# Encoder block on eight cores: first GLU unit on consecutive tokens, weight expansion and angles dealt over units, other-token loads and second deviation later

## The chip, the cores and the metric

One Trainium2 chip, eight cores, one launch. Every core runs the same program on its own data: two cores share a sequence of the batch, each owns every second block of 128 tokens (2,048 tokens) and computes keys and values of the other 2,048 ("other tokens") as well. The metric is device time in microseconds of the slowest core. An execution is given by the median over runs, and one further execution is profiled.

## The reference, cut to what matters

```python
proj = jnp.einsum('bsd,de->bse', h, w_in[l])
q, k, v, glu, gates = jnp.split(proj, SPLIT_POINTS, axis=-1)
q = apply_rope(q.reshape(B, S, N_HEADS, 2, HEAD_DIM), cos, sin)
k = apply_rope(k.reshape(B, S, N_HEADS, 2, HEAD_DIM), cos, sin)
...
lam = exp(sum(lambda_q1 * lambda_k1)) - exp(sum(lambda_q2 * lambda_k2)) + lam_init
att = chunk_causal_diff_attention(q, k, v, lam)
...
ga, gb = jnp.split(glu + b_glu[l], 2, axis=-1)
u = ga * jax.nn.sigmoid(gb)
u = causal_depthwise_conv(u, dw_kernel[l], dw_bias[l])        # 31 taps
u = jax.nn.silu(layer_norm(u, conv_ln_g[l], conv_ln_b[l]))
conv = jnp.einsum('bsc,cd->bsd', u, w_pw2[l]) + b_pw2[l]
...
mixed = jnp.einsum('bsd,de->bse', g_att * att + g_conv * conv, w_out[l])
h = layer_norm(DEEPNORM_ALPHA * h + mixed, ln1_g[l], ln1_b[l])
ff = squared-ReLU MLP of h;  h = layer_norm(DEEPNORM_ALPHA * h + ff, ...)
```

Width 1,024, eight heads, 4,096 tokens a sequence, four sequences.

## The kernel before

Five instruction streams are written out by hand, one per engine, and meet at semaphores. Stages: sixteen GLU and convolution units, 32 projection units of head 0, the pointwise stage, the attention of eight heads (with the projections of the next head between its batches), then the MLP in four token groups. The change lies ahead of the attention.

**GLU units.** Unit u (0 to 15) takes one half of the tokens (hf) and one group of 128 channels (c). `step(u)` gives hf 0, 1, 0, 1 for units 0-3, 4-7, 8-11, 12-15, with c 0-3 twice, then 4-7 twice. On TensorE `glu` (L741) makes three groups of matmuls: t = 0 and t = 1 with 512 tokens each (16 matmuls each, value and gate parts), t = 2 with the 256 halo tokens (`xh`). `phase_tokens` takes the tokens of a group strided, so that each covers half of the phases of all eight blocks; unit 0 therefore needs both loads of its half, `xo_bf` 0 and 1. PSUM holds two groups: group g waits until VectorE has finished group g-2 (`s_u`). ScalarE takes the sigmoid (L1032), VectorE multiplies into `ust` (L1263) and masks the first column (L1270).

**Shuffle and convolution.** SP's queue writes `ust` to DRAM (`ud`, L398) and reads it back shuffled (`U2`, L403), one after the other, and between units gathers the results the same way (`zd` L411, `cm` L416). TensorE's `conv` (L756), 40 matmuls, follows three units later: conv(u-3) behind glu(u), then `stats(u-4)` (L767, L771). conv(13) and conv(14) follow unit 15, conv(15) follows projection units 0 to 3. Its stationary operand `Wm` is the tap weights `dwl` expanded by a mask: `taps(c)` on VectorE (L1245), two instructions of 2,560 elements back to back, behind units 0 to 3 and 8 to 11. `bias` (L1279) empties the convolution, POOL's `squares` (L559) follow, four buffers `Wm` serve.

**Tables.** At the very start VectorE makes the rotary angles (12 operations on 1,024 elements, L1205 to L1224), ScalarE the sine tables (L1038) and the exponentials of lambda (L1041).

**Projection units.** Unit u: TensorE eight matmuls (L837), ScalarE copies the value part (L1058), VectorE multiplies with cosine and sine (L1367, L1368), POOL combines (L613, L614). From unit 8 on four PSUM banks turn. Units 0 to 7 use own tokens, 8 to 15 the other tokens of loads `xn` 0 and 1, 16 to 31 alternate with loads 2 and 3; TensorE waits for `d_xn` at units 8, 12, 16 and 24.

**Layer norm of the convolution.** Per half: `norm` (mean, variance), ScalarE's `root`, `split` into three bf16 parts, TensorE's `spread` (L789) broadcasts them to PSUM, ScalarE copies them to `bmean` and `brstd` (L1054). Then, per group n of 32, POOL `center` (L567), VectorE `scale` (L1319), ScalarE `silu` (L1070), and TensorE `pw2` (L808), 32 outputs of eight matmuls, emptied by `pointwise` (L1076). The second half's copies come behind pointwise(7), since `bmean` and `brstd` are still in use; centres 0 to 10 lie between the projection units.

**POOL's queue** issues all casting loads, in this order: first GLU weights, `xo_bf` 0 and 1, halo 0, second weights, constants, tap weights (L542), weights 2 and 3, `xo_bf` 2 and 3, halo 1. Later: `wqkv` 0 and 1 at step 12, `xn` 0 at step 14 (L582), `xn` 1 and 2 behind step 15, `wpw` (L648) behind the last squares, `xn` 3 behind rope 7.

Of the kernel before, what the change touches and what calls it, by code (L numbers as in the profile page):

```python
# [127 lines left out]
def declare(nc, es):  # L128
# [26 lines left out]
    class Region:  # L155
# [90 lines left out]

    k.xh = [xh0, Region(turn_at).put("xh1", [128, KC, 256], BF16)]
# [77 lines left out]
        "s_cst s_ang s_trig s_lam s_lexp s_consts "  # L325
# [59 lines left out]
def program_sp(k):  # L385
# [21 lines left out]
    def gather(m):  # L407
# [6 lines left out]
        if hf:  # L414
            sp.wait_ge(s["s_wm"], c + 2)
# [118 lines left out]
def program_pool(k, units, slots):  # L534
# [3 lines left out]
    load_xt(k, 1)  # L538
    load_xh(k, 0)
    load_wgl(k, 1)  # L540
# [20 lines left out]
    def center(n):  # L561
        tg, c = n // KC, n % KC
        po.wait_ge(s["d_cr"], 16 * (8 if tg // 2 else 6))
        po.wait_ge(s["s_bc"], 2 * (tg // 2) + 1)
        if n >= NT:
            po.wait_ge(s["s_z"], n - NT + 1)
        po.tensor_tensor(out=in_blocks(k.t1[n % NT][:, :]), in0=raw_cut(k, n), in1=by_block(k.bmean[:, :], tg % 2),  # L567
                         op=ALU.subtract).then_inc(s["s_t0"], 1)
# [27 lines left out]
    load_xn(1)  # L596
    load_xn(2)
# [49 lines left out]
    po.wait_ge(s["s_conv"], 32)  # L647
    po.dma_start(out=k.wpw[:, :, :], in_=k.w_pw2[:, :].rearrange("(k p) n -> p k n", p=128)).then_inc(s["d_wpw"], 16)  # L648
# [5 lines left out]
    load_xn(3)  # L654
    center(2)
# [62 lines left out]
def program_pe(k, units, slots):  # L718
# [3 lines left out]
    def glu(u):  # L722
        hf, c = step(u)
        pe.wait_ge(s["d_wgl%d" % (c % NG)], 16 * (c // NG + 1))
        for t in range(3):
            g = 3 * u + t
            n = 256 if t == 2 else 512
            if c == 0 and t == 0:
                pe.wait_ge(s["d_xt%d" % (2 * hf)], 16)
                pe.wait_ge(s["d_xt%d" % (2 * hf + 1)], 16)  # L730
# [4 lines left out]
            for part in range(2):  # L735
                for kk in range(KC):
                    rhs = k.xh[hf][:, kk, :] if t == 2 else phase_tokens(k, kk, hf, t)
                    bank = P8[:, 2 * part + g % 2, 0:n]
                    if t < 2:
# [5 lines left out]
    def conv(u):  # L745
        hf, c = step(u)
        pe.wait_ge(s["s_wm"], c + 1)
# [188 lines left out]
    for u in units[8:NB]:  # L936
# [3 lines left out]
        if u.u == 18:  # L940
# [79 lines left out]
def program_act(k, units, slots):  # L1020
# [14 lines left out]
    def tables():  # L1035
        for i, dst in enumerate((k.sinT, k.cosT)):
            ac.wait_ge(s["s_ang"], i + 1)
            ac.activation(out=dst[:, :, :], in_=k.ang2[:, :, :], func=AF.Sin, bias=0.0,  # L1038
                          scale=1.0).then_inc(s["s_trig"], 1)
        ac.wait_ge(s["s_lam"], 1)  # L1040
# [8 lines left out]
    def spread(hf, i):  # L1049
        ac.wait_ge(s["s_spread"], 2 * hf + i + 1)  # L1050
        if hf:
            ac.wait_ge(s["s_t1" if i else "s_t0"], 16)
        dst = k.brstd if i else k.bmean
        ac.copy(out=dst[:, :].rearrange("p (b n) -> p b n", b=2), in_=P8[:, 2 * hf * i:2 * hf * i + 2, :]).then_inc(s["s_bc"], 1)  # L1054
# [25 lines left out]
    tables()  # L1080
    for u in range(2 * KC):
        gate(u)
    root(0)
# [22 lines left out]
    spread(1, 0)  # L1106
    spread(1, 1)
# [38 lines left out]

    waiting = []
# [45 lines left out]
def program_dve(k, units, slots):  # L1193
# [5 lines left out]
    def tables():  # L1199
        ve.wait_ge(s["s_cst"], 1)  # L1200
        own.mark(ve.tensor_copy(out=k.posf[:, :], in_=k.posi[:, :]))
        c1 = 6.28125
        c2 = 2 * PI - c1
        own.hold()
        own.mark(ve.tensor_tensor(out=k.ang[:, :, :], in0=k.posf[:, :].unsqueeze(2).broadcast_to([128, NB, 32]),  # L1205
                                  in1=k.invf[:, :].unsqueeze(1).to_broadcast([128, NB, 32]), op=ALU.mult))
        for i in range(2):
            if i == 1:
                own.mark(ve.tensor_scalar(out=k.ang[:, :, :], in0=k.ang[:, :, :], scalar1=0.5 * PI, scalar2=None, op0=ALU.add))
            own.hold()  # L1210
            own.mark(ve.tensor_scalar(out=k.angi[:, :, :], in0=k.ang[:, :, :], scalar1=1.0 / (2 * PI), scalar2=None,
                                      op0=ALU.mult))
            own.hold()
            own.mark(ve.tensor_copy(out=k.angn[:, :, :], in_=k.angi[:, :, :]))
            own.hold()
            if i == 1:
                ve.wait_ge(s["s_trig"], 1)
            own.mark(ve.scalar_tensor_tensor(out=k.ang2[:, :, :], in0=k.angn[:, :, :], scalar=-c1, in1=k.ang[:, :, :],
# [462 lines left out]
```

## Time and profile before

| | us |
|---|---|
| median of three runs | 1701.71 |
| lowest of them | 1700.52 |
| profiled execution | 1709.5 |
| its span on the slowest core (core 2) | 1708.5 |
| its spans over the eight cores | 1686.2 to 1708.5 |

Busy on core 2: TensorE 1625.3 us (95%), weight loads 1027.9 (60%), VectorE 930.6 (54%), ScalarE 769.5 (45%), POOL 457.2 (27%). Shares over the whole span hide where an engine waits. So the stretch ahead of the attention has to be read from waits and timelines. In such a row the bracket at the end is the idle time of the engine in front of the instruction and what ended it; xN is the number of instructions merged into one row, and two rows of one engine can overlap slightly since ends of matmuls are modelled. A row "DMA to landing" gives the time from issue to landing of the loads of one tile: the shortest, the median and the longest of those issued in the stretch; the last number of an issue row is its median. `PE` is TensorE, `DVE` VectorE, `ACT` ScalarE, `SPq` the issue on SP's queue.

### The profile page before, as it was taken

Reading aid. Unit: us, or ns where it says so; the run is one execution under the profiler, and the core shown is the slowest. Engines: PE = TensorE matmul, PEld = TensorE weight load, DVE = VectorE, ACT = ScalarE, POOL = GpSimd, SP = SyncE. Lnnn points to the kernel's source line nnn. Section 1 sums busy time; section 2 is a strip of 40 time slices with the busy share of each in tenths; the row PEclk is TensorE's granted clock in tenths of the full one; section 3 lists DMA queues with packets and bytes.
Section 4 is the critical chain, followed back from the end, with each engine's and each line's share of the span. In section 5 each row is a group of like instructions: output and inputs, shape, how many; then the busy total and the mean of one; then the engine's idle time right before and its main releaser. Section 6 shows DMA issues by size and latency. Waiting matters only on the chain.

```text
span 1708.5 us, 42668 instructions; the slowest of 8 cores (1686.2 to 1708.5 us)
## 1 busy us (share of the span) xinstructions
PE 1625.3 (95%) x15584; PEld 1027.9 (60%) x15584; DVE 930.6 (54%) x2429; ACT 769.5 (45%) x974; POOL 457.2 (27%) x965
## 2 busy tenths in 40 slices
PE   3999978998999999999999999999999999999997
PEld 1565665457777777777777777766544444444443
DVE  4638355534475655656556565566543472572635
ACT  2111123756666666666666666677531220220210
POOL 2124157523343433434334333321100000000000
PEclk9999987878999999999999999999999999999999
DMA  9754686023252523435224121083545446545441
GB/s 140 139 121 132 119 161 105 1 44 51 42 76 45 104 45 47 78 45 96 54 38 86 21 36 21 17 162 92 189 156 173 171 174 184 184 151 173 172 173 74
DMA packets 154219, 174.70 MB, mean 102 GB/s; under 512 B 120224, under 2 KB 131872, under 8 KB 145184
## 3 DMA queue, kind: packets, MB, share of 16 engines
q1 hardware_dynamic: 131520, 109.34, 24.4%
q0 software_dynamic: 22496, 62.63, 19.5%
q8 instruction: 130, 2.13, 0.5%
q14 instruction: 73, 0.60, 0.1%
HBM read 179.00 MB, written 34.60 MB: 125 GB/s over the span
## 4 chain that ended last, share of the span: by engine, by line
PE 82%; DVE 6%; DMA 5%; issue 4%; ACT 1%; POOL 0%; DVEq 0%; SPq 0%; ACTq 0%; POOLq 0%
PE P L837 16%; PE P L887 13%; PE P L975 13%; PE P L1006 11%; PE P L866 8%; PE P L846 7%; PE P L808 4%; PE P L741 3%; PE P L905 2%; DMA cm<-dwl 2%; DMA zd<-cq 2%; PE P L995 2%; PE P L756 1%; DMA ud<-ust 1%; DVE Wm L1245 1%
## 5 line engine op out<-in xcount | busy, mean ns | idle before, releaser
L1120 ACT ACTIVATE PT<-P 128x1024 bf16<-128x1024 f32 (+1 forms) x576 | 531.0, 974 | 247.2 <-PE P L866 246.1
L887 PE MATMUL P<-VX,PT 128*128 128x129 bf16 x4352 | 310.0, 222 | 11.9 <-DVE PT L1374 5.8
L887 PEld LDWEIGHTS P<-VX,PT 128*128 128x128 bf16 x4352 | 281.3, 99 | 48.6 <-issue 16.7
L837 PE MATMUL P<-wqkv,xo_bf 128*128 128x384 bf16 x1024 | 202.2, 335 | 4.7 <-DVE rb L1368 4.7
L866 PE MATMUL P<-KQ 64*128 64x128 bf16 x4352 | 183.6, 219 | 12.6 <-ACT PT L1120 6.0
L1364 DVE CAST VX<-P 128x128 bf16<-128x128 f32 x224 | 65.1, 291 | 226.0 <-PE P L837 224.1
L613 POOL TENSOR_TENSOR kq<-ra,rb 128x128 bf16<-128x128 f32 (+1 forms) x256 | 109.6, 428 | 246.2 <-DVE rb L1368 239.0
L866 PEld LDWEIGHTS P<-KQ 64*128 64x128 bf16 x4352 | 128.8, 94 | 49.6 <-issue 16.9
L837 PE MATMUL P<-wqkv,xn 128*128 128x256 bf16 x1024 | 146.2, 281 | 1.6 <-DVE rb L1368 1.5
L741 PE MATMUL P<-xo_bf,wgl 128*128 128x512 bf16 x512 | 114.4, 382 | 25.9 <-DMA xo_bf<-xoT 25.9
L837 PEld LDWEIGHTS P<-wqkv,xo_bf 128*128 128x128 bf16 x1024 | 93.1, 99 | 68.6 <-issue 7.7
L846 PE MATMUL P<-xo_bf,wg 128*128 128x512 bf16 x512 | 123.4, 380 | 0.9 <-DVE rb L1368 0.4
L614 POOL TENSOR_TENSOR kq<-rb,ra 128x128 bf16<-128x128 f32 (+1 forms) x256 | 116.4, 455 | 0.0
L837 PEld LDWEIGHTS P<-wqkv,xn 128*128 128x128 bf16 x1024 | 92.1, 100 | 33.7 <-issue 3.2
L1176 ACT ACTIVATE hr<-P 128x512 f32<-128x512 f32 x64 | 38.2, 597 | 162.5 <-PE P L975 156.8
L1525 DVE SCALAR_TENSOR_TENSOR h<-h,P 128x512 f32<-128x512 f32 x32 | 20.1, 683 | 158.8 <-PE P L1006 150.3
L707 POOL DMA_DIRECT2D y<-h x16 | 8.5, 533 | 362.3 <-DVE h L1450 362.3
L620 POOL TENSOR_SCALAR rs<-rs 128x1 f32<-128x1 f32 x128 | 29.9, 234 | 271.4 <-DVE junk L1389 271.3
L741 PEld LDWEIGHTS P<-xo_bf,wgl 128*128 128x128 bf16 x512 | 49.8, 98 | 83.8 <-issue 27.8
L1367 DVE TENSOR_TENSOR ra<-P,cosT 128x256 f32<-128x256 f32 (+1 forms) x256 | 89.2, 348 | 18.2 <-ACT VX L1058 13.0
L975 PE MATMUL P<-h1T,Wb 128*128 128x512 bf16 x448 | 98.0, 379 | 0.0
L1032 ACT ACTIVATE sgb<-P,pv 128x512 f32<-128x512 f32 (+1 forms) x48 | 29.6, 616 | 150.6 <-PE P L741 150.6
(138 smaller groups left out, 2221.2 us busy)
## 6 DMA issues: line engine op xcount, KB each, us to landing
W<-wfb SPq DMA_DIRECT2D x26, 1024.0 KB, 5.3
Wb<-wfb SPq DMA_DIRECT2D x26, 1024.0 KB, 4.8
wfb<-w_ff POOLq DMA_DIRECT2D x16, 1024.0 KB, 8.9
Wc<-wfb SPq DMA_DIRECT2D x12, 1024.0 KB, 4.8
xo<-xown POOLq DMA_DIRECT2D x16, 512.0 KB, 3.6
y<-h POOLq DMA_DIRECT2D x16, 512.0 KB, 4.1
wqkv<-w_qkv POOLq DMA_DIRECT2D x8, 768.0 KB, 8.6
ud<-ust SPq DMA_DIRECT2D x16, 320.0 KB, 4.5
```

The costliest lines, as they stand in the source:

```text
L613: po.tensor_tensor(out=QK[:, :, 0, :], in0=RA[:, cs, 0, :], in1=RB[:, cs, 1, :], op=ALU.subtract)
L614: po.tensor_tensor(out=QK[:, :, 1, :], in0=RB[:, cs, 0, :], in1=RA[:, cs, 1, :], op=ALU.add).then_inc(s["s_qk"], 1)
L741: mm = pe.matmul(bank, k.wgl[c % NG][:, kk, part * 128:(part + 1) * 128], rhs, start=(kk == 0), stop=(kk == KC - 1))
L808: mm = pe.matmul(P8[:, 4 + (o + 2) % 4, :], k.wpw[:, c, dc * 128:(dc + 1) * 128], k.zT[tg % 2][:, c, :], start=(c == 0), stop=(c == KC - 1))
L837: mm = pe.matmul(P8[:, u.bank, c0:384], block_tokens(k, kk, u.i), k.wqkv[u.h % 2][:, kk, c0:384], start=(kk == 0), stop=(kk == KC - 1))
L846: mm = pe.matmul(P8[:, u.bank, :], wg[:, kk, part * 128:(part + 1) * 128], own_tokens(k, kk, u.i // 2), start=(kk == 0), stop=(kk == KC - 1))
L866: mm = pe.matmul(P8[:, 2 * b.buf + c, i * 128:(i + 1) * 128], KQ[64 * c:64 * c + 64, key_block(sl), :], KQ[64 * c:64 * c + 64, 3 * b.j + 1 ...
L887: mm = pe.matmul(P8[:, 4 + b.jj % 2, c * 129:(c + 1) * 129], pt[:, c, i * 128:(i + 1) * 128], k.VX[b.h % 2][:, sl, 0:129], start=(b.first ...
L975: mm = pe.matmul(P8[:, f % 4, :], k.W[q % NW][:, c, (f % 4) * 128:(f % 4 + 1) * 128], k.h1T[:, c, :], start=(c == 0), stop=(c == KC - 1))
L1006: mm = pe.matmul(P8[:, 4 * hf + tbl, :], k.hidT[:, 8 * g8 + fl, tbl * 128:(tbl + 1) * 128], k.W[q % NW][:, fl, :], start=(g8 == 0 and fl = ...
L1120: ac.activation(out=k.PT[b.n % NP][:, :, 0:n], in_=P8[:, 2 * b.buf:2 * b.buf + 2, 0:n], func=AF.Exp, bias=0.0, scale=0.125).then_inc(s["s_ ...
L1367: ve.tensor_tensor(out=RA[:, cs], in0=T, in1=cosb, op=ALU.mult)
```

## The change

Unit 0 takes consecutive tokens (`own_tokens`) in its first two groups, so that each needs one load only; its products are written to `ust` in four cuts. The expansion of tap weights is cut into halves: `behind(u)` issues the first half behind the biases of a unit, `between(u)` the second between the two products of the next one. The angles are dealt out in the same places over units 4 to 8, the sine tables follow gate 8, and the lambdas are computed in front of the attention. On POOL's queue the second GLU weights go ahead of the halo, `xn` 1 and 2 move behind squares 31, `wpw` behind `xn` 3. The second half's mean gets a buffer of its own (`bmean2`), its norm, split and deviation come at projection units 12, 16 and 20 (before 8, 10, 12), its spread at unit 26 (18) with the copy at 27, and the second deviation is read by `scale` straight from PSUM.

```diff
+    k.bmeans = [k.bmean, Region(vx_at - 4160).put("bmean2", [128, 1024], F32)]
...
@@ gather (SP)
         if hf:
-            sp.wait_ge(s["s_wm"], c + 2)
+            sp.wait_ge(s["s_wm"], 2 * c + 4)
...
@@ POOL
     load_xt(k, 1)
+    load_wgl(k, 1)
     load_xh(k, 0)
-    load_wgl(k, 1)
...
         if u == 14:
             load_xn(0)
-    load_xn(1)
-    load_xn(2)
     for e in range(26, 30):
         squares(e)
...
     rope(units[3])
     squares(30)
     squares(31)
-    po.wait_ge(s["s_conv"], 32)
-    po.dma_start(out=k.wpw[:, :, :], ...)
+    load_xn(1)
+    load_xn(2)
     po.wait_ge(s["s_trig"], 2)
     po.memset(k.VX[0][:, :, 128:129], 1.0).then_inc(s["s_ones"], 1)
     center(1)
     for u in units[4:8]:
         rope(u)
     load_xn(3)
+    po.wait_ge(s["s_conv"], 32)
+    po.dma_start(out=k.wpw[:, :, :], ...)
     center(2)
...
@@ glu (TensorE)
-            if c == 0 and t == 0:
-                pe.wait_ge(s["d_xt%d" % (2 * hf)], 16)
-                pe.wait_ge(s["d_xt%d" % (2 * hf + 1)], 16)
+            if u == 0 and t < 2:
+                pe.wait_ge(s["d_xt%d" % t], 16)
+            if u == 4 and t == 0:
+                pe.wait_ge(s["d_xt2"], 16)
+                pe.wait_ge(s["d_xt3"], 16)
...
-                    rhs = k.xh[hf][:, kk, :] if t == 2 else phase_tokens(k, kk, hf, t)
+                    rhs = k.xh[hf][:, kk, :] if t == 2 else phase_tokens(k, kk, hf, t) if u else own_tokens(k, kk, t)
...
@@ conv (TensorE)
-        pe.wait_ge(s["s_wm"], c + 1)
+        pe.wait_ge(s["s_wm"], 2 * c + 2)
...
         whole(u)
-        if u.u == 18:
+        if u.u == 26:
             spread(1, 0)
...
@@ ScalarE
     def spread(hf, i):
         ac.wait_ge(s["s_spread"], 2 * hf + i + 1)
-        if hf:
-            ac.wait_ge(s["s_t1" if i else "s_t0"], 16)
-        dst = k.brstd if i else k.bmean
+        dst = k.brstd if i else k.bmeans[hf]
...
-    tables()
+    ac.wait_ge(s["s_cst"], 1)
     for u in range(2 * KC):
         gate(u)
+        if u == 8:
+            tables()
...
-        if u.u == 9:
+        if u.u == 13:
             root(1)
+        if u.u == 27:
+            spread(1, 0)
...
-    spread(1, 0)
-    spread(1, 1)
     for n in range(16, 32):
         silu(n)
...
+    lambdas()
     waiting = []
...
@@ VectorE
+    def between(u):
+        if 1 <= u <= 4:
+            taps(u - 1, 1)
+        elif 9 <= u <= 12:
+            taps(u - 5, 1)
+        if 5 <= u <= 8:
+            angles(3 * (u - 5) + 2)
+
+    def behind(u):
+        if u < 4:
+            taps(u, 0)
+        elif 8 <= u < 12:
+            taps(u - 4, 0)
+        if 4 <= u < 8:
+            angles(3 * (u - 4))
+            angles(3 * (u - 4) + 1)
...
+            if t == 1:
+                between(u)
             ve.wait_ge(s["s_sig"], g + 1)
+            if u == 0 and t < 2:
+                for j in range(4):
+                    cut = slice(j * 128, (j + 1) * 128)
+                    mm = ve.scalar_tensor_tensor(out=k.ust[0][:, :, 4 * t + j, 4:20], ...)
+                mm.then_inc(s["s_u"], 1)
+                continue
...
@@ scale (VectorE)
-        if n % 16 == 0:
-            ve.wait_ge(s["s_bc"], 2 * (tg // 2) + 2)
+        if n == 0:
+            ve.wait_ge(s["s_bc"], 2)
+        if n == 16:
+            ve.wait_ge(s["s_spread"], 4)
+        rstd = P8[:, 2:4, :].rearrange("p b n -> p (b n)") if tg // 2 else k.brstd[:, :]
...
-    tables()
+    vectors()
     for u in range(2 * KC):
         glu(u)
-        if u == 0:
-            ve.wait_ge(s["d_cb"], 32)
-        if u < 4:
-            taps(u)
         if u >= 3:
             bias(2 * u - 6)
             bias(2 * u - 5)
-        if 8 <= u < 12:
-            taps(u - 4)
+        behind(u)
...
-        if u.u == 8:
+        if u.u == 12:
             norm(1)
-        if u.u == 10:
+        if u.u == 16:
             split(0, k.mean)
-        if u.u == 12:
+        if u.u == 20:
             deviation(1)
```

The diff leaves out the reshaped access patterns and the bodies of the angle operations, which are the same twelve as before, one call each; `behind` calls two of them and `between` one.

## Rows read from the trace of the kernel before

**Rows 1.** Spans and mean granted TensorE clocks of two of the eight cores.

```profile
core 0: 1701.7 us, clock 0.990
...
core 2: 1708.5 us, clock 0.975
```

**Rows 2.** Timeline of core 2, first units: start us, duration us, engine, line, operation.

```profile
25.87 8.36 PE L741 MATMUL P<-xo_bf,wgl 128*128 128x512 bf16 x32 [25.87 <-DMA xo_bf<-xoT]
...
34.06 1.91 PE L741 MATMUL P<-xh,wgl 128*128 128x256 bf16 x16
...
37.94 5.56 DVE L1245 TENSOR_TENSOR Wm<-cm,cb 128x2560 bf16<-128x2560 bf16 x2 [0.41 <-DMA cm<-dwl]
...
67.86 7.07 PE L741 MATMUL P<-xo_bf,wgl 128*128 128x512 bf16 x32
```

**Rows 3.** Waits, core 2, 0 to 360: who waited for what, total us, times, longest.

```profile
PE P L741 <- DVE ust L1263: 6.7, 7, 1.2
```

**Rows 4.** Timeline of core 2 around the last convolution unit.

```profile
218.21 2.50 PE L756 MATMUL P<-U,Wn 128*128 128x128 bf16 x40
...
216.60 1.82 POOL L582 DMA_DIRECT2D xn<-xnT  x2
...
239.35 4.38 PE L756 MATMUL P<-U,Wn 128*128 128x128 bf16 x40 [8.35 <-DMA U<-ud]
...
246.76 0.94 POOL L648 DMA_DIRECT2D wpw<-w_pw  x1
```

**Rows 5.** Timeline of core 2: a projection unit that waited, and the first pointwise matmul.

```profile
264.75 2.72 PE L837 MATMUL P<-wqkv,xo_bf 128*128 128x384 bf16 x8 [2.68 <-DVE rb L1368]
...
288.85 4.38 PE L808 MATMUL P<-zT,wpw 128*128 128x512 bf16 x16
```

**Rows 6.** Timeline: pointwise stage on core 0, first exponential on core 2.

```profile
317.36 4.87 PE L808 MATMUL P<-zT,wpw 128*128 128x512 bf16 x14 [3.44 <-ACT zT L1070]
...
359.34 1.28 ACT L1120 ACT_TABLE_LOAD   x1 [0.54 <-PE P L866]
```

**Rows 7.** Issues of three first loads (timeline) and, by tile, first and later landings.

```profile
2.25 1.81 POOL L513 DMA_DIRECT2D xo_bf<-xoT  x2
...
DMA to landing us min/median/max: 17.4/20.0/22.6
...
4.90 0.59 POOL L508 DMA_DIRECT2D wgl<-w_glu  x1
...
DMA to landing us min/median/max: 26.7/26.7/26.7
```

**Rows 8.** Timeline of core 2: two units with weight expansion, then two without.

```profile
127.28 7.18 DVE L1245 TENSOR_TENSOR Wm<-cm,cb 128x2560 bf16<-128x2560 bf16 x2
...
127.29 7.07 PE L741 MATMUL P<-xo_bf,wgl 128*128 128x512 bf16 x32
...
179.08 7.07 PE L741 MATMUL P<-xo_bf,wgl 128*128 128x512 bf16 x32
...
190.97 7.07 PE L741 MATMUL P<-xo_bf,wgl 128*128 128x512 bf16 x32
```

**Rows 9.** Timeline of core 2, ScalarE: a sine table and the sigmoid's usual wait.

```profile
23.18 1.06 ACT L1038 ACTIVATE sinT<-ang 128x1024 f32<-128x1024 f32 x1
...
107.29 0.69 ACT L1032 ACTIVATE sgb<-P,pv 128x512 f32<-128x512 f32 x1 [6.21 <-PE P L741]
```

**Rows 10.** Chain that ended last, core 2: start us, duration us, what.

```profile
198.11 4.60 DMA ud<-ust
...
221.00 10.94 DMA ud<-ust
```

**Rows 11.** DMA issues by line and landing times of the other-token loads, core 2.

```profile
wpw<-w_pw POOLq DMA_DIRECT2D x1, 2048.0 KB, 20.3
...
U<-ud SPq DMA_DIRECT2D x12, 320.0 KB, 3.8
...
DMA to landing us min/median/max: 12.6/17.5/20.7
```

More of the change, by code:

```diff
@@ L654, in program_pool @@
     load_xn(3)
+    po.wait_ge(s["s_conv"], 32)
+    po.dma_start(out=k.wpw[:, :, :], in_=k.w_pw2[:, :].rearrange("(k p) n -> p k n", p=128)).then_inc(s["d_wpw"], 16)
     center(2)
@@ L1035, in tables, with lambdas @@
     def tables():
-        for i, dst in enumerate((k.sinT, k.cosT)):
+        for i, (dst, angle) in enumerate(((k.sinT, k.ang2), (k.cosT, k.ang))):
             ac.wait_ge(s["s_ang"], i + 1)
-            ac.activation(out=dst[:, :, :], in_=k.ang2[:, :, :], func=AF.Sin, bias=0.0,
+            ac.activation(out=dst[:, :, :], in_=angle[:, :, :], func=AF.Sin, bias=0.0,
                           scale=1.0).then_inc(s["s_trig"], 1)
+    def lambdas():
         ac.wait_ge(s["s_lam"], 1)
@@ L1050, in spread @@
         ac.wait_ge(s["s_spread"], 2 * hf + i + 1)
-        if hf:
-            ac.wait_ge(s["s_t1" if i else "s_t0"], 16)
-        dst = k.brstd if i else k.bmean
-        ac.copy(out=dst[:, :].rearrange("p (b n) -> p b n", b=2), in_=P8[:, 2 * hf * i:2 * hf * i + 2, :]).then_inc(s["s_bc"], 1)
+        dst = k.brstd if i else k.bmeans[hf]
+        ac.copy(out=dst[:, :].rearrange("p (b n) -> p b n", b=2), in_=P8[:, 0:2, :]).then_inc(s["s_bc"], 1)
     def rows(u):
@@ L1196, in program_dve, with vectors @@
     mix_bank = {u.i: u.bank for u in units if u.kind == "mix"}
-    def tables():
+    def vectors():
         ve.wait_ge(s["s_cst"], 1)
         own.mark(ve.tensor_copy(out=k.posf[:, :], in_=k.posi[:, :]))
[L1202 to L1218, printed above, removed]
-                                             op0=ALU.mult, op1=ALU.add))
-            own.hold()
-            own.mark(ve.scalar_tensor_tensor(out=k.ang2[:, :, :], in0=k.angn[:, :, :], scalar=-c2, in1=k.ang2[:, :, :],
-                                             op0=ALU.mult, op1=ALU.add))
-            own.hold()
-            ve.tensor_scalar(out=k.ang2[:, :, :], in0=k.ang2[:, :, :], scalar1=-3.141592, scalar2=3.141592,
-                             op0=ALU.max, op1=ALU.min).then_inc(s["s_ang"], 1)
         ve.tensor_tensor(out=k.lq[:, 0:64], in0=k.pr0[:, 128:192], in1=k.pr0[:, 192:256], op=ALU.mult)
@@ L1340, in program_dve @@
     bias(29)
-    ve.wait_ge(s["s_consts"], 1)
     ve.wait_ge(s["s_trig"], 2)
@@ L1475, in program_dve @@
     diff, norm, ready, rows = None, [], [], []
+    lambdas()
     for slot in slots[:2]:
```

60 lines of the change are left out of this document (45 added, 15 removed).

## Prediction

> **What bounds the kernel now.** I read the spans of the cores first, then the waits up to 360 us, the chain that ended last, and the timelines of the stretches where that chain leaves TensorE. The change ends in front of the attention stage, so only the first 360 us matter; there the reader is to see a TensorE that is nearly always busy and stands still at a few places. I work on core 2, the slowest of the profiled execution at 1708.5 us, and look at core 0 beside it, which is 6.8 us shorter at a higher mean clock [rows 1]. What stands on the chain in this stretch: the start waits for two token loads until 25.87 [rows 2]; seven times the halo group of a GLU unit waits for VectorE, 6.7 us in all, 1.2 at most [rows 3]; the last convolution unit waits 8.35 us for its shuffled rows and then runs slowly, 4.38 us where the unit before it took 2.50 [rows 4]; a projection unit waits 2.68 us for VectorE and also runs slowly [rows 5]. On core 0 the pointwise stage stands still for 3.44 us [rows 6].
>
> **First units.** The first token load lands at 2.25 + 17.4 = 19.65, the second at 3.2 + 22.6 = 25.8 [rows 7]. The first group of matmuls can start 6.2 us earlier. 32 matmuls took 8.36 us at the start and 7.07 later [rows 2, 8]; I put the 1.3 us of slow start on the first group, 4.8 us, which ends at 24.5. The second group then waits for the second load and ends near 29.4. The halo group needs the halo load; together with the second weight load, which is now issued ahead of it, that pair is in by 4.9 + 26.7 = 31.6 [rows 7], so unit 1 begins at 33.5 and not at 34.06 + 1.91 = 36.0 [rows 2]. Most of these 2.5 us is lost again at once: the tap weights land at 37.94 [rows 2], in a queue whose bytes ahead are the same. VectorE stands in the first half expansion till then. Half an expansion is 5.56 / 2 = 2.8 us [rows 2]: first half to 40.8, gate product (0.75, an estimate from ScalarE's 0.69 for the same tile [rows 9]) to 41.5, second half to 44.3, next product to 45.1. Unit 2 begins there. From then on each half lies under one group of matmuls, 7.07 / 2 = 3.5 us. Units 2 and 3 take 7.07 + 1.91 = 9.0 each and the first convolution 2.5: unit 4 begins at 65.6 instead of 67.86 [rows 2]. Gain 2.3 us; bounds 0 (the second half delays a product that TensorE wants) and 2.5 us.
>
> **Units 9 to 12.** Four units with an expansion lie between 127.29 and 179.08, 12.95 us each; the next took 11.89 [rows 8]. The two halves took 7.18 us beside POOL's squares [rows 8], 3.6 each. With one half behind the biases and one between the two products, VectorE's last delayed product ends about 9.7 us into the unit, and TensorE wants its bank at 11.9. So all of it goes: 4 x 1.06 = 4.2 us. If the order doesn't help, nothing goes: bounds 0 and 4.2.
>
> **Angles, tables, lambdas.** The twelve angle operations are dealt over units 4 to 8, three a unit, which have no expansions in units 5 to 8 (unit 4 has its last half). They are cheaper than the expansion halves that fit into the same places, so I cost them at nothing; without that cover a unit would pay up to a half's 2.8 us. ScalarE gets two sine activations of 1.06 us and one table load of 1.28 us [rows 6, 9] behind unit 8, 3.4 us in a wait of 6.21 [rows 9]. The sigmoid's table comes back behind the matmuls, 1.28 us later, and the bank it delays has about 2 us left: nothing. The Trainium skill ("ScalarE: Activation LUTs", What ACT_TABLE_LOAD costs) puts a switch at 2.66 us with its drain; by that the first product of unit 9 would come 0.7 us late, and the gain would be 0.7 us smaller. By the row it is not. The exponential's table is loaded for the lambdas before the scores instead of 0.4 us behind them [rows 6]: 0.3 us gained, at most 1.3. Cutting one product into four and reading the second deviation from PSUM are a few tenths on VectorE, under other work.
>
> **Behind the last shuffle.** TensorE now reaches the last convolution unit 2.3 + 4.2 = 6.5 us earlier: it was free at 239.35 - 8.35 = 231.0, now at 224.5. Its rows come by two transfers from SP's queue. They move 6.5 us earlier too, since what starts them is VectorE's work in units 12 to 15. The first transfer took 10.94 us with both other-token loads in flight, issued at 216.60, and 4.60 us a little earlier without them [rows 4, 10]. These loads now stand behind the squares of this very unit. So: 221.0 - 6.5 + 4.6 = 219.1, and the second transfer 3.8 (the median of twelve [rows 11]): rows are there at 223.1, before TensorE. The wait of 8.35 goes, and the slow matmuls behind it, 4.38 - 2.50 = 1.9. The bounds are 16.7 us earlier behind this unit, or, if the first transfer still takes 10.9, 10.2 us.
>
> **What is late next: the loads.** The pointwise weights were issued 7.4 us behind the start of that unit, 1.9 of it the slow matmuls [rows 4]; the two token loads stand there now, at 224.5 + 5.5 = 230.0. Two of them move as much as the pointwise weights, which took 20.3 us with a gather in flight [rows 11]: the second lands at 250.3. It is needed by projection unit 16. The unit behind that stood at 264.75 [rows 5] and can now begin about 1.4 later than 250.3 (estimate: 24.1 us from there to the first pointwise matmul at 288.85 over 15 units and one spread), 251.7. I leave these 24.1 us [rows 5] as they are: they held 1.3 us of slow matmuls behind a wait, which the wait for the load gives again, and the second deviation's 3.6 us of VectorE still lie in it. The first pointwise matmul comes at 275.8, 13.0 us earlier. Bounds for one load in line: 6.2 us (25.8 - 19.65 [rows 7]) and 12.6 us (the first other-token load beside a gather [rows 11]); at 12.6 the second lands at 255.2 and 8.1 us are gained. The pointwise weights go from before the third load's place to behind it: five loads' worth from 230.0, at 20.3 / 2 = 10.2 each, end at 281, at a mix of 20.3 for two and 6.2 for three at 268.9. I take the latter, since the gathers end early in the queue; then the weights are in before 275.8. POOL's order gains two issues of 0.91 us [rows 4] in front of the centring and ropes 4 to 7 and loses one: VectorE's scale and TensorE's units 6 and 7 wait for these, 0.9 us that the load's wait swallows.
>
> **Second mean.** Its copy has a buffer of its own and comes in projection unit 27; ScalarE's 1 us there is covered by four banks. The deviation is no longer copied. On core 2 TensorE bounds the pointwise stage, so nothing is gained there. On core 0 the 3.44 us go [rows 6].
>
> **Sum.** 13.0 + 0.3 = 13.3 us on core 2. The profiled execution took 1709.5 us, 7.8 above the median of 1701.71: 1709.5 - 13.3 - 7.8 = 1688.4; I say **1688**. Everything behind 360 us moves along as it is.
>
> **Rivals.**
> *The loads don't bind.* Loads near 6.2 us each, the wait of 2.68 and the slow matmuls behind it (1.3) go too: 16.7 + 2.7 + 1.3 + 0.3 = 21, 1681; where the 3.44 us count as well, 1677. For it: the loads at the start came at that pace. Against: every load beside a gather or shuffle took 12.6 us or more. 0.15.
> *The loads eat nearly all.* Ten us each, the pointwise weights land at 281 to 287 and hold up the pointwise stage: 2 to 8 us gained, 1693 to 1700. 0.15.
> *The other side: slower.* All five at 12.6 us: the weights land at 230.0 + 63 = 293.0, 4.2 us behind the old 288.85; 1706. It decides as soon as they land behind 289. For it: they are now last in the queue, and transposes join in. The Trainium skill ("DMA: Bandwidth & Descriptors", Issuing engines are not separate DMA queues) says that transfers of all engines share the same 16 DMA engines: moving a load takes no traffic away, it only decides who waits. The 4.60 and 10.94 us agree. Against: the last load of such a queue measured faster than the first. 0.08.
> *The dealt expansions don't do what is said*, a product on VectorE coming too late in each unit: the 6.5 us are missing, the last wait still goes, and the loads start 6.5 us later: 1695. 0.10.
> Forecast, 8 to 17 us gained, 1684 to 1693: 0.52.
>
> **Range.** 1677 to 1702 leaves out the slower case and the tails. Two per cent, about what a measurement of this kernel can tell from no change, is 34 us. No case reaches it: faster 0.02, same 0.96, slower 0.02, the rest being what I have not thought of.
>
> **What would show it.** No halo group waiting for VectorE's products in units 9 to 12, and their period 11.9; unit 4 at 65.6; the last convolution without a wait and at 2.5 us; its first transfer near 4.6 us; then new waits of TensorE for xn at projection units 12 and 16, the second ending near 250; first pointwise matmul near 276, the wait in front of it naming VectorE or TensorE, not wpw. I am wrong if the last convolution still waits, if the pointwise weights land behind 276, or if the gain is there at 360 us and gone at the end.

## The result and the profile after

| us | before | after |
|---|---|---|
| median of 21 runs each | 1702.78 | 1697.6 |
| lowest | 1696.35 | 1693.4 |
| profiled execution | 1709.5 | 1697.2 |
| its spans over the cores | 1686.2 to 1708.5 | 1685.8 to 1696.2 |

Two of the 21 executions before and three after are slow, with the cores of a die at a lower granted clock; medians in this document hold such executions, ratios leave them out. The ratio of after to before, run against run, is 0.9959 with a 95% interval of 0.9946 to 0.9972: 7.0 us, 4.8 to 9.2; the two medians differ by 5.2. The forecast was 13.7, so about half of it came: a gain clear of zero, and far below two per cent. Spans and clocks after, as in [rows 1]:

```profile
core 0: 1696.2 us, clock 0.987
...
core 2: 1692.7 us, clock 0.987
```

I compare by marks: the start of one event on each core, and the median of that over the eight cores. They are surer than the total of a single execution: behind the attention the cores scatter by some microseconds from execution to execution. "The way" is the time from the first matmul on other tokens (projection unit 8) to the first pointwise matmul, core by core and then the median.

| us | before | after |
|---|---|---|
| halo group of unit 4 | 74.0 | 75.7 |
| the same of unit 8 | 121.6 | 123.3 |
| the same of unit 13 | 185.3 | 182.7 |
| last convolution unit | 237.7 | 226.6 |
| first matmul on other tokens | 249.6 | 237.1 |
| first pointwise matmul | 285.0 | 290.1 |
| first attention score | 349.7 | 348.0 |
| end | 1693.7 | 1689.5 |

The last convolution unit comes 11.1 us earlier, and the first pointwise matmul 5.1 later. The way grew from 35.3 to 52.9. The pointwise stage became 6.8 shorter, and 1.7 us are left at the attention.

The profile after, in the order of the prediction, core 2 unless another is named. First units, as [rows 2], timeline of TensorE and VectorE:

```profile
16.85 5.26 PE L744 MATMUL P<-xo_bf,wgl 128*128 128x512 bf16 x16 [16.85 <-DMA xo_bf<-xoT]
...
51.49 7.07 PE L744 MATMUL P<-xo_bf,wgl 128*128 128x512 bf16 x32
...
61.22 0.75 DVE L1302 SCALAR_TENSOR_TENSOR ust<-P,pv,sgb 128x512 bf16<-128x512 f32 x1 [5.55 <-DMA ud<-ust]
...
62.12 3.57 PE L744 MATMUL P<-xh,wgl 128*128 128x256 bf16 x16 [3.57 <-DVE ust L1302]
...
68.97 1.24 PE L744 MATMUL P<-xo_bf,wgl 128*128 128x512 bf16 x5
```

Unit 3 began at 51.49, 4.3 us earlier than before (55.78). Then VectorE stood still for 5.55 us: unit 3 writes the buffer `ust` of unit 1, and that buffer's shuffle write had not landed. The shuffle transfers issued between 43 and 68 us on this core, the time from issue to landing (shortest, median, longest):

```profile
L399 SPq DMA_DIRECT2D ud<-ust x3: 320/533/573, 44.1 to 67.3; - x3
...
DMA to landing us min/median/max: 3.6/4.6/16.9
```

The write issued at 44.1 took 16.9 us and landed at 61.0, beside the loads of weights, tokens and halo; the median of the six transfers is 4.6. In the kernel before the same write was issued later:

```profile
L398 SPq DMA_DIRECT2D ud<-ust x1: 326/326/326, 47.8 to 47.8; - x1
...
DMA to landing us min/median/max: 14.1/14.1/14.1
```

It landed at 61.9. Issued 3.7 earlier, the write landed 0.9 earlier. Unit 4 begins at 68.97, 1.1 later than before. Units 9 to 12, as [rows 8]:

```profile
128.40 7.07 PE L744 MATMUL P<-xo_bf,wgl 128*128 128x512 bf16 x32
...
175.95 7.07 PE L744 MATMUL P<-xo_bf,wgl 128*128 128x512 bf16 x32
```

The four units take 47.55 us, 11.89 each. ScalarE behind unit 8, as [rows 9]:

```profile
125.97 1.28 ACT L1041 ACT_TABLE_LOAD   x1
127.27 1.06 ACT L1041 ACTIVATE sinT<-ang 128x1024 f32<-128x1024 f32 x1
...
132.15 1.28 ACT L1035 ACT_TABLE_LOAD   x1 [2.88 <-PE P L744]
133.45 0.69 ACT L1035 ACTIVATE sgb<-P,pv 128x512 f32<-128x512 f32 x1
```

No matmul waited for these. Now the stretch of [rows 4, 5], on core 0, the slowest:

```profile
228.86 2.50 PE L759 MATMUL P<-U,Wn 128*128 128x128 bf16 x40
...
248.93 5.93 PE L840 MATMUL P<-wqkv,xn 128*128 128x256 bf16 x32 [5.92 <-DMA xn<-xnT]
255.53 1.03 PE L840 MATMUL P<-wqkv,xn 128*128 128x256 bf16 x8 [0.68 <-DMA xn<-xnT]
...
264.31 1.46 PE L840 MATMUL P<-wqkv,xo_bf 128*128 128x384 bf16 x8
276.61 1.87 PE L840 MATMUL P<-wqkv,xn 128*128 128x256 bf16 x8 [10.84 <-DVE rb L1404]
280.89 2.72 PE L840 MATMUL P<-wqkv,xo_bf 128*128 128x384 bf16 x8 [2.41 <-DVE rb L1404]
```

The last convolution unit waits for nothing and takes 2.50. Then there are two waits for loads, and a new one of 10.84 us that names VectorE (10.8 to 13.2 over the eight cores). Who waited for whom between 225 and 300 on this core (total us, times, longest):

```profile
PE P L840 <- DVE rb L1404: 15.9, 6, 10.8
...
POOL kq L612 <- DMA KQ<-kq: 14.8, 1, 14.8
DVE ra L1403 <- POOL kq L613: 14.5, 2, 12.3
```

TensorE waits for VectorE, VectorE for POOL, POOL for a DMA `KQ<-kq`. These are the transposes of keys and queries (`turn_kq`): POOL may write a `kq` buffer again only when its transpose has landed. The transposes, and the pointwise weights beside them:

```profile
L437 SPq DMA_TRANSPOSE KQ<-kq x1: 7533/7533/7533, 259.3 to 259.3; - x1
...
DMA to landing us min/median/max: 15.7/15.7/15.7
...
L655 POOL DMA_DIRECT2D wpw<-w_pw x1: 881/881/881, 242.1 to 242.1; - x1
...
DMA to landing us min/median/max: 31.9/31.9/31.9
```

The weights land at 242.1 + 31.9 = 274.0, the transposes at 259.3 + 15.7 = 275.0. VectorE right behind that wait:

```profile
275.87 0.29 DVE L1403 TENSOR_TENSOR ra<-P,cosT 128x128 f32<-128x128 f32 x1 [12.33 <-POOL kq L613]
...
276.28 0.94 DVE L1348 RECIPROCAL rstd<-msq 128x128 f32<-128x128 f32 x1
...
279.88 0.42 DVE L1403 TENSOR_TENSOR ra<-P,cosT 128x256 f32<-128x256 f32 x1
```

From 276.28 to 279.88 it works on the second deviation, which now stands behind unit 20's rope, and TensorE waits another 2.41 (2.41 on each of the eight cores).

### The profile page after: what moved, and what is told of

The parts are those of the page before. It is cut to its first block, busy times and chain, and to the rows that moved or that the text cites. A ratio compares the mean times of both kernels' runs of the same rounds, so it can differ in the third digit from the quotient of the medians.

```text
span 1696.2 us, 42670 instructions; the slowest of 8 cores (1685.8 to 1696.2 us)
## 1 busy us (share of the span) xinstructions
PE 1608.3 (95%) x15584; PEld 1021.3 (60%) x15584; DVE 925.1 (55%) x2435; ACT 768.7 (45%) x973; POOL 460.1 (27%) x965
## 4 chain that ended last, share of the span: by engine, by line
PE 86%; DMA 5%; DVE 3%; issue 3%; ACT 1%; POOL 1%; DVEq 0%; ACTq 0%; SPq 0%; POOLq 0%
PE P L840 15%; PE P L890 13%; PE P L978 13%; PE P L1009 11%; PE P L869 8%; PE P L849 7%; PE P L744 6%; PE P L811 3%; PE P L908 2%; PE P L759 2%; DMA ud<-ust 2%; PE P L998 2%; DMA xh<-xhT 2%; ACT PT L1125 1%; DMA KQ<-kq 1%
## 5 line engine op out<-in xcount | busy, mean ns | idle before, releaser
L840 PE MATMUL P<-wqkv,xo_bf 128*128 128x384 bf16 x1024 | 198.7, 330 | 4.5 <-DVE rb L1404 4.5
L840 PE MATMUL P<-wqkv,xn 128*128 128x256 bf16 x1024 | 146.2, 280 | 18.2 <-DVE rb L1404 11.4
```

What stands on the lines that cost most here:

```text
L840: mm = pe.matmul(P8[:, u.bank, c0:384], block_tokens(k, kk, u.i), k.wqkv[u.h % 2][:, kk, c0:384], start=(kk == 0), stop=(kk == KC - 1))
```

## The experiments

**One part at a time.** Four questions come first. Except where an interval is given, each run below is read from one profiled execution, so its marks say more than its total. Is it the weights' load that holds the transposes? Is it that load or the last one, whichever it is? What do the moved loads do alone, and what the moved deviation?

The kernel after, with `wpw` issued behind the rope of unit 16, which itself is behind the first transposes' landing:

```diff
     load_xn(3)
-    po.wait_ge(s["s_conv"], 32)
-    po.dma_start(out=k.wpw[:, :, :], ...)
...
         rope(u)
+        if u.u == 16:
+            po.wait_ge(s["s_conv"], 32)
+            po.dma_start(out=k.wpw[:, :, :], ...)
```

> The changed kernel with one load moved: the pointwise weights are issued behind the rope of projection unit 16, so behind the first transposes of keys, and no longer behind the third other-token load. In the changed kernel the first transpose landed 15.7 us after its issue on core 0 (275.0), 1.0 us behind the pointwise weights (274.0), and POOL stood 14.8 us. Theory D (the first transposes don't land before the casting loads that are in flight at their issue): the transpose lands 1 to 3 us behind the third other-token load (261.3), near 263; POOL's wait falls to 3 to 5 us, TensorE's wait of 10.8 us goes; the weights land near 277 and the first pointwise matmul comes at 278 to 282 (290.1 median of the cores in the changed kernel). Rival V (VectorE is late because the second deviation moved to unit 20): the wait of TensorE stays over 8 us wherever the load stands, and the first pointwise matmul comes at 288 to 292. Rival N (transposes are slow next to each other, whatever else is in flight): POOL's wait stays at 12 to 15 us.

Measured: 1688.19 us beside 1700.14; first pointwise matmul 276.4, the way 41.4. Its waits on core 0, same stretch:

```profile
PE P L841 <- DVE rb L1405: 6.9, 6, 3.8
...
POOL kq L612 <- DMA KQ<-kq: 3.1, 1, 3.1
```

The transposes took 4.0 us. 11.5 of the 17.6 us by which the way had grown are this one load.

The kernel after, with the two loads exchanged (`wpw`, then `load_xn(3)`):

> The changed kernel with the pointwise weights issued ahead of the third other-token load, as before, at the same place in POOL's queue. The same bytes are in flight when the transposes are issued. Theory D (the transposes land behind whatever casting load is last): no change, the transpose lands near 275, 1 to 3 us behind the third other-token load, which is now last, and the first pointwise matmul stays at 289 to 292. Rival P (only the pointwise weights, 2 MB with rows of 2 KB, hold the transposes up): the transpose lands 4 to 6 us earlier, first pointwise matmul at 284 to 287.

Measured: 1691.09; the way 52.0, against 52.9. The first pointwise matmul came at 286.9, which is in the rival's range, but this execution was already 2.5 us earlier at the first matmul on other tokens (234.6); so the landings decide. On core 0 the weights landed at 257.4, the third token load at 264.2, the transposes at 264.5. On all eight cores the first transposes land 0.3 to 0.5 us behind the third token load, and 7.0 to 7.8 behind the weights. So they wait for the last load in flight, not for the weights as such.

The kernel before, with the loads moved and nothing else:

> The kernel before with only the three loads moved as in the change (other-token loads 1 and 2 behind squares 31, pointwise weights behind load 3). Theory D: the last convolution unit loses its wait of 8 us and starts 9 to 10 us earlier (229 to 231 against 239.7, median of the cores), then 5 to 6 us of wait for the first moved load and 10 to 13 us behind the transposes; first pointwise matmul 4 to 9 us later than before (289 to 294 against 285.0), total 4 to 9 us longer than before. What I had forecast of this part: first pointwise matmul 8 to 10 us earlier (275 to 277).

Measured: 1702.64; last convolution unit 229.8, first pointwise matmul 287.5, the way 47.2, the attention at 352.2. The first matmul on other tokens comes 9.3 us earlier (240.3), the stall in front of the last convolution and the slow matmuls behind it being gone, and the way takes 11.9 more. The theory had the direction, its size was too large (4 to 9 us later). Moved alone, the loads are worth nothing: the attention starts 2.5 us later than before.

The kernel before, with the second mean and deviation of after and nothing else:

> The kernel before with only the second half's layer norm changed: own buffer for the mean, norm, split and deviation at projection units 12, 16 and 20, deviation read from PSUM. In the prediction: first pointwise matmul as before or up to 3 us earlier, the wait of 3.4 us in the pointwise stage goes. The stage from the first pointwise matmul to the first score took 64.7 us before and 57.9 in the changed kernel (medians of the cores). Theory D+: the stall of 3.4 us and the slow matmuls behind it both hang on these copies, so the stage takes 58 us here too and the first score comes 7 to 10 us earlier (340 to 343 against 349.7). Rival: half of the shortening comes from elsewhere (the table of the exponential, the loads), stage 61 to 62 us.

Measured: 1701.96; pointwise stage 58.0 (before 64.7), but the way 38.8 (before 35.3); the attention at 346.2, 3.5 earlier and not the 7 to 10 expected. 6.7 are gained behind and 3.2 to 3.5 given back ahead. Where, timeline of core 0:

```profile
268.43 0.94 DVE L1308 RECIPROCAL rstd<-msq 128x128 f32<-128x128 f32 x1
...
273.03 2.72 PE L838 MATMUL P<-wqkv,xo_bf 128*128 128x384 bf16 x8 [3.24 <-DVE rb L1370]
```

The deviation runs as one piece right behind a rope that had itself waited for the transposes, and TensorE waits for its banks.

The kernel after, with loads and deviation put back, so that only the GLU units are new:

> This is the kernel after with the loads and the second deviation put back as before: what is left is the first unit on consecutive tokens and the expansion and angles dealt over the units. Theory: in the kernel after, unit 13 starts 2.6 us earlier than before (182.7 against 185.3, medians over the cores), all of it from units 9 to 12, so unit 13 starts at 181 to 183 here too. The two loads that sat in front of the last shuffle are back, so the last conv unit waits for its U for some 8 us again and starts at 235 to 238 (before: 239.7); the first pointwise matmul at 281 to 284 (285.0); a total 2 to 4 us below the kernel before. Rival: the stall eats what the units gave, because the loads land when they land: the last conv unit at 239 to 240, and a total within 1 us of before.

Measured: 1700.55 beside 1701.89; unit 13 at 182.3, last convolution unit 233.8, the way 35.4, first pointwise matmul 280.6, the attention at 345.5, 4.2 earlier than before. The gain of the units is not eaten by the stall. At the attention it is more than the 1.7 of the whole kernel after; by the totals of single executions (1.3 us) nothing can be said. Unit 4's halo group came at 73.8 here, 1.9 earlier than in the profile after, with the same code up to there.

**The start.** The kernel after with a third staging buffer:

```diff
+    k.ust.append(r.put("ust2", [128, 8, 8, 20], BF16))
...
-        rows = k.ust[u % 2][:, :, :, :].rearrange("p q j n -> p (q j) n")
-        if u >= 2:
-            ve.wait_ge(s["d_ud%d" % (u % 2)], 16 * (u // 2))
+        rows = k.ust[u % 3][:, :, :, :].rearrange("p q j n -> p (q j) n")
+        if u >= 3:
+            ve.wait_ge(s["d_ud%d" % (u % 3)], 16 * (u // 3))
```

> The kernel after with one edit: the GLU rows of the units go through three staging buffers (ust) and not two, so that unit 3 does not wait for the shuffle write of unit 1, which in the kernel after is issued at 46.1 and lands 18.2 us later, behind the loads of tokens that are in flight. Theory (the first units' gain is eaten by that write): VectorE's wait of 6.2 us at unit 3 is gone, unit 4 starts at 70 to 73 (after: 75.7 by the median of the cores, 73.6 in two later runs of the same start), and the total is 2 to 4 us below the kernel after. Rival (the start is bound by the loads of tokens and of halos themselves): unit 4 at 73 to 76 and the same total as the kernel after.

Measured: halo group of unit 4 at 70.3, and the profiled execution 1689.23. TensorE on core 0:

```profile
49.55 7.07 PE L746 MATMUL P<-xo_bf,wgl 128*128 128x512 bf16 x32
56.45 1.91 PE L746 MATMUL P<-xh,wgl 128*128 128x256 bf16 x16
59.07 2.50 PE L761 MATMUL P<-U2x,Wm 128*128 128x128 bf16 x40 [0.71 <-DMA U2x<-ud]
61.41 7.07 PE L746 MATMUL P<-xo_bf,wgl 128*128 128x512 bf16 x32
```

VectorE's wait is gone, unit 3 is followed at once by its halo. 70.3 is 3.7 us ahead of the kernel before, and two further runs with the third buffer (below) gave 70.4 and 70.1. So the first units do gain once the buffer allows it, and more than the 2.3 forecast.

**The loads' places.** The kernel after with the first two token loads issued as soon as the last shuffle has been read back. That is one rope, one centring and two squares earlier in POOL's queue, not three ropes as the expectation says; on core 0 they are issued 0.4 us ahead of the last convolution unit in place of 5.5 behind it:

```diff
-    load_xn(1)
-    load_xn(2)
...
     for u in units[0:3]:
         rope(u)
+    po.wait_ge(s["d_u23"], 64)
+    load_xn(1)
+    load_xn(2)
     po.wait_ge(s["s_conv"], 28)
```

> The kernel after with one edit: the first two loads of other tokens issued as soon as the last shuffle has been read back, three ropes earlier. In the kernel after TensorE waits 5.9 to 6.6 us for the first of them. Theory: that wait shrinks to 0 to 2 us, but the time to the first pointwise matmul is set by the weight load, which is issued by a wait on the conv units and lands when it did: the first pointwise matmul within 2 us of the kernel after (290.1, or 288 to 292), and the total within 3 us of it. Rival (the loads run in turn, so two earlier ones make the third and the weights earlier too): the weights land 3 to 5 us earlier relative to the last conv unit, and the first pointwise matmul at 284 to 287.

Measured: 1687.41; TensorE waits 0.6 us for a token load on core 0, first pointwise matmul 283.6, the way 47.2. My theory missed here and the rival held: the weights landed 42.0 us behind the last convolution unit and not 45.1. The transposes still took 15.8 us and landed 1.1 behind the weights. The total was 10.2 us below the kernel after's median where 3 were allowed, from a single execution whose first units were 2.8 us earlier.

The dose. The weights' load in two halves, one in its place, one behind unit 16:

```diff
+    def load_wpw(half):
+        cut = slice(4 * half, 4 * half + 4)
+        po.dma_start(out=k.wpw[:, cut, :], in_=k.w_pw2[512 * half:512 * half + 512, :]...)
...
+    load_wpw(0)
...
+        if u.u == 16:
+            load_wpw(1)
```

> A dose for the transposes' wait: the kernel after with the load of the pointwise weights in two halves, the first where the whole stands (behind the third load of other tokens), the second behind the rope of unit 16, which is behind the first transposes' landing. In the kernel after the whole load lands 12.7 us behind the third load of tokens (274.0 against 261.3) and the transposes land 1.0 us behind it. Theory D (a transpose issued while a casting load of GpSimd is in flight lands only behind it): the first half lands some 6 us behind the third load of tokens, the first transposes 1 to 3 us behind that half, 6 us earlier than in the kernel after relative to the first other-token matmul, GpSimd waits 8 to 10 us in place of 14.8, the way from the first other-token matmul to the first pointwise one is 46 to 49 us (after: 53.0; load moved whole: 41.6), and transposes issued during the second half land with it in turn. Rival (transposes are slow beside any load, in proportion to their own work and not to what is left of the load): the way is 51 us or more.

Measured, profiled execution 1689.59: the way 45.8, just below the 46 to 49 of the theory, against 52.9 for the whole and 41.4 for none ahead. POOL waits 10.2 us for the transposes on core 0, 14.8 with the whole load:

```profile
L655 POOL DMA_DIRECT2D wpw<-w_pw x2: 762/772/782, 235.3 to 260.4; - x2
...
DMA to landing us min/median/max: 8.1/15.5/23.0
...
L437 SPq DMA_TRANSPOSE KQ<-kq x2: 4304/5096/5887, 248.5 to 254.5; - x2
...
DMA to landing us min/median/max: 6.4/8.8/11.1
```

The first half lands at 235.3 + 23.0 = 258.3, the transposes at 248.5 + 11.1 = 259.6. The whole series on core 0, every landing being issue plus time to landing:

| run | transpose issued | landed | last load landed |
|---|---|---|---|
| before | 264.4 | 270.8 | 267.8 |
| after | 259.3 | 275.0 | 274.0 |
| loads only | 260.8 | 276.7 | 275.7 |
| loads exchanged | 248.8 | 264.5 | 264.2 |
| tokens early | 252.6 | 268.4 | 267.3 |
| halves | 248.5 | 259.6 | 258.3 |
| weights behind, first transposes | 255.3 | 259.3 | 256.2 |
| weights behind, later transposes | 270.6 | 278.2 | 276.9 |

With a load in flight for long, the transposes take anything from 7.6 to 15.9 us and land 0.3 to 1.3 behind it. With none for most of their time they take 4.0, and later 3.7. In between lies the kernel before: 3.4 us of a load were left, and they took 6.4. A share of bandwidth in proportion to their own bytes would not move with the load's end. The other cores say the same: where 8 us or more of a load are left, the first transposes land 0.3 to 1.4 us behind its end on every core.

It is not so for every transfer of SP's queue. In the kernel after, core 0, a gather was issued when the first two token loads were in flight:

```profile
L417 SPq DMA_DIRECT2D cm<-zd x1: 360/360/360, 236.4 to 236.4; - x1
...
DMA to landing us min/median/max: 11.0/11.0/11.0
```

It took 11.0 us where the one at 218.2 took 4.2, but it landed at 247.4, ahead of both (248.6 and 255.2) and 26.6 ahead of the weights. The shuffle write of [rows 10] landed at 231.9, the later of the two loads beside it only at 238.2. Such transfers are slowed beside loads; only the transposes end behind the last one.

The run with the weights behind the transposes again, for an interval:

> The kernel after with the one edit of the first call again (the pointwise weights loaded behind the first transposes), now for an interval. One look gave 1688.19 beside 1700.14 before. Theory D with the marks of that look: a ratio to the kernel before of 0.991 to 0.994, the kernel after having 0.9959, so some 4 to 8 us below the kernel after; rival (the one look was a lucky one): a ratio of 0.995 to 0.997.

Measured: 1685.3 us, ratio 0.9893 (0.9869 to 0.9916), lower than both theories said; the way 41.9. Its interval doesn't touch that of the kernel after (0.9946 to 0.9972).

**All together.** The third buffer, the early tokens and the late weights:

> The kernel after with three edits: the third staging buffer, the load of the pointwise weights issued behind the first transposes of keys and queries, and the first two loads of other tokens issued three ropes earlier, but still behind the last shuffle's read. Theory: the start gains 2 to 4, the wait of 5.9 to 6.6 us for the first of those loads shrinks to 1 to 3, and the transposes land within 4 us as with the moved weight load. So the first pointwise matmul at 267 to 272 (after: 290.1; with only the weight load moved: 276.4), and a total of 1672 to 1682 us, 20 us or more below the kernel before. Rival (every load taken earlier delays something that is read at that time): the pointwise matmul at 274 to 277 and a total as with only the weight load moved, 1686 to 1690.

Measured: 1681.05 us, ratio 0.988 (0.986 to 0.990), first pointwise matmul 270.4, the way 36.6, no wait for a token load on core 0 and about 2 us on three others. The longest wait of TensorE there, core 0:

```profile
259.08 1.88 PE L844 MATMUL P<-wqkv,xo_bf 128*128 128x384 bf16 x8 [3.75 <-DVE rb L1408]
```

That is the deviation in one piece again, so one run more deals it over units 20 to 23:

```diff
-        if u.u == 20:
-            deviation(1)
+        if 20 <= u.u < 24:
+            dealt(u.u - 20)
```

> The same with one more edit: VectorE's part of the second deviation (one reciprocal and five small operations, 3.6 to 4.9 us in one piece between the ropes of units 20 and 21) is dealt over four units. With the deviation alone moved, the way from the first other-token unit to the first pointwise matmul was 3.5 us longer than before (38.9 against 35.4), with a wait of 3.2 us of TensorE for a rope right behind that piece; with the weight load moved too that wait is 3.8. Theory (the piece stands in the ropes' way, and with that gives back half of what the move brings in the pointwise stage): TensorE's wait of 3 to 4 us is gone, and the time to the first pointwise matmul and the total are 2.5 to 4 us below the run with the three edits. Rival (VectorE is full there, so that the same work delays as much in four pieces): the same to 1 us.

Measured: 1680.01 us, ratio 0.9881 (0.9854 to 0.9907); first pointwise matmul 269.6, the way 36.8. The wait is gone and the time is the same: my theory missed, by the number. But the rival's reason (VectorE is full) isn't what the waits of core 0 show:

```profile
PE P L844 <- DVE rb L1424: 9.4, 8, 2.1
...
PE P L815 <- DMA wpw<-w_pw: 2.3, 1, 2.3
```

TensorE arrives earlier and then waits for the weights, which were issued behind the transposes at 251.4 and landed 16.5 later, at 267.9. So it is on three cores. On the other five it waits 2.7 to 3.1 us for ScalarE's `silu`, as on core 4:

```profile
267.55 4.84 PE L815 MATMUL P<-zT,wpw 128*128 128x512 bf16 x15 [2.94 <-ACT zT L1077]
```

There the weights landed at 266.6, and the `silu` behind POOL's centring and VectorE's scaling ended at 267.2; on all five the weights were in 0.2 to 0.6 us before it. So there are two bounds, the load and this chain, and dealing alone changes nothing as long as both stand. A load in pieces between the transposes was not tried in this combination, and no run shortens the chain.

## Why the prediction missed

Steps that held:
- *Units 9 to 12*: 4 x 1.06 = 4.2 forecast. The period is 11.9, and unit 13 comes 2.6 earlier where unit 8 is 1.7 later: 4.3.
- *Angles and tables*: nothing, as said. The sine followed the table load at once (125.97 + 1.28 = 127.25 against 127.27), and its price was hidden. The Trainium skill ("ScalarE: Activation LUTs", What ACT_TABLE_LOAD costs) counts a drain on top. These rows show none: the sigmoid in front ended at 125.95 (125.48 + 0.47 in the timeline), the load began at 125.97. On core 2 the exponential starts 1.28 us behind the first score (before 1.68): 0.4 gained, 0.3 forecast.
- *The last shuffle*: on core 2 the first transfer took 4.2, the second 3.4, and the rows were there at 223.2, forecast 223.1. Wait and slow matmuls are gone.
- *The loads*: second token load in at 251.2 on core 2 (forecast 250.3), unit behind 16 at 252.46 (251.7), pointwise weights at 271.7 (268.9), ahead of their use. The pace, a mix of slow and fast loads, was right.

Steps that failed:
1. *"I leave these 24.1 us as they are."* This is the main miss. The stretch from the unit behind 16 to the first pointwise matmul took 289.97 - 252.46 = 37.5 us on core 2. It holds the first transposes, whose completion POOL waits for, and in the new order two loads are still in flight when they are issued (259.3 on core 0, the loads landing at 261.3 and 274.0). Priced by the row I had used for the shuffle (4.60 against 10.94 [rows 10]), it would have been there to see: I asked of one SP transfer what is in flight beside it, and not of the next. The rival that ended slower named "transposes join in" but charged them as load on the weights, when the price is what they wait. The Trainium skill ("DMA: Bandwidth & Descriptors", Issuing engines are not separate DMA queues) says that transfers of all engines share the same DMA engines; the table is in line with it, since SP's transposes depend on POOL's loads, but it does not show why they end with the last of them. The experiments put 11.5 us of the 17.6 on this. The rival "the loads eat nearly all" named 1693 to 1700, and 1697.6 lies in it, but its condition (weights landing at 281 to 287) did not occur: they were in at 274.0. None of the three signs of being wrong came either; the mark that missed was the first pointwise matmul, at 290 and not near 276.
2. *The second deviation "still lies in it" at no price.* It was moved to unit 20, directly behind the rope that waits for the transposes. The run with this part alone paid 3.5 us on the way. What is left of the 17.6, 2.6 us, no run separates.
3. *First units, 2.3 us.* It was -1.7 by the median mark. The sum priced `dwl`, halo and token loads, but not the two buffers `ust`: an earlier unit 3 meets the write of unit 1, which lands hardly earlier. The price of `dwl` was wrong as well, the other way: on core 2 the first half expansion began at 35.30 and not at 37.94, and unit 3 came at 51.49 where the forecast's steps give 54.1. With a third buffer 3.7 us appear. The profile after is a late one here: the seven executions with this start code gave marks from 73.0 to 75.7, median 73.4, and the three with the old start 74.0 to 74.4. So the units gained about 0.6 as a rule, against 2.3 forecast.
4. *Second mean: 0 on core 2.* The pointwise stage of the median core became 6.8 us shorter, 6.7 with this part alone. On core 2 the profile of before had another cause over it, the granted clock in 289 to 359, against the kernel after in 290 to 348 (columns: stretch, its length, busy time and count of each engine, granted clock, DMA share, GB/s). The first fence is before, the second after:

```profile
289.00:359.00 70.00, 69.02 (x283) 29.18 (x282) 30.13 (x28) 40.30 (x58) 35.22 (x32) 0.81 0.03 6
```

```profile
290.00:348.00 58.00, 56.79 (x282) 26.25 (x288) 20.82 (x25) 38.65 (x57) 30.91 (x30) 1.00 0.04 8
```

   At 0.81 TensorE is busy for all 70 us and hides the stall; cores 2 and 3 took 70.1 us there, the other six 63.5 to 66.0 with the stall open. On core 0 I took the one wait of 3.44; the other 3.3 of the 6.7 are shorter waits and slower matmuls there.
5. *The core.* The base held (1701.7 against 1702.8), but the gain was read on a core that stood for no other but core 3: 5.4 of the 7.8 us subtracted lie in this one stage (70.1 against the median 64.7) at the clock of 0.81. After, the profiled execution (1697.2) lies at the median (1697.6).

On the marks: 4.3 gained by units 9 to 12, 1.7 lost by the first units, 9.9 gained by the last shuffle, 12.5 in all at the first other-token unit; then 17.6 lost on the way and 6.8 gained in the pointwise stage: 1.7 at the attention. The errors of 1 and 4 have opposite signs, and that kept the result inside the range: without the 6.7 us that I had put at nothing it would have been 1704, above the range's 1702. That is luck. The end gained 4.2 by the marks and 7.0 by the ratio; between attention and end the two profiled executions differ by 2.5 us, which no step of mine explains and which stays open. The late start of the profile after (2.3 us behind the median of its code) would account for most of what the marks lack against the ratio; that is an inference, not shown.

## What to carry to other kernels

When a load is moved out of one transfer's way, list every DMA that will be issued while it is in flight, on all queues, and who waits for each: here transposes ended with the last load and not after their own few microseconds, and shuffle writes and gathers took two to four times as long. Issue a large load right behind the last small transfer that somebody waits for, even if it then comes later itself. And an edit that makes work earlier needs as many buffers as the unchanged transfers take to free them.

## What was not expected

- A transpose that takes 3.7 us alone took 15.7 to 18.1 over the cores of the kernel after, with a casting load of 2 MB in flight, and the issuing instruction on SP 7.5 to 9.3 in place of 1.4. It ended 0.3 to 1.3 us behind the load in six rows of the table; the other two had little of a load left. Whether order in a queue or sharing of the engines does this, no run tells.
- The shuffle write of 320 KB took 15.7 to 18.2 us among the start's loads (12.8 to 15.6 in the kernel before, issued later), and 4.6 otherwise.
- Half of the pointwise weights (1 MB) took 8.1 to 9.9 us over the cores with nothing ahead, the whole 14.6 to 17.7 where it was issued behind the transposes. The 20.3 of [rows 11] had a third load and a gather beside it.
